# Attention pairs, sample group and output projection of a hybrid decoder layer in another order, on eight cores

### What does this kernel compute?

```python
def dilated_branch_prompt(q, k, v, rel_bias, window, dilation):
    ...
    s = jnp.einsum('brnqhe,brnkhe->brnhqk', qb, kk, preferred_element_type=jnp.float32) * E ** -0.5
    ...
    s = jnp.where(valid[None, None, :, None], s + bias, NEG_BIG)
    m = jnp.max(s, axis=-1, keepdims=True)
    p = jnp.exp(s - m)
    l = jnp.sum(p, axis=-1, keepdims=True)
    o = jnp.einsum('brnhqk,brnkhe->brnqhe', p, vv.astype(jnp.float32)) / jnp.transpose(l, (0, 1, 2, 4, 3, 5))
    ...

def trunk_layer(...):
    z = rmsnorm(x, g_mix) @ w_in
    ...
    attn_out = attn_fn(heads(aq), ak, av)
    ...
    mix = jnp.concatenate([attn_out.reshape(B, S, ATTN_WIDTH), mlstm_out.reshape(B, S, MLSTM_WIDTH),
                           hgrn_out.reshape(B, S, HGRN_WIDTH)], axis=-1)
    x = x + mix.astype(x.dtype) @ w_out
    u = rmsnorm(x, g_ffn) @ w_up
    x = x + jnp.square(jax.nn.relu(u)) @ w_down
```

### What was edited?

The step list is reordered: scores of pair 0 go ahead of the last query slot, the masks of the first four heads are added earlier, the sample group's query blocks are built pair by pair, its steps are spread over the pairs, and the products of the heads with `w_out` (k = 4 to 7) are made two column blocks at a time between and behind the pairs. Products of pairs 0 to 2 (k = 0 to 2) become a step of their own behind pair 3's last transpose, and only k = 3 is left in `out_slot`. To free the PSUM banks, the pairs' values use bank 6 alone, the sample group's later steps bank 7, and the eight outputs of `w_out` share banks 0 to 2. The loads of the `w_out` chunks are asked for in other places. Sizes and arithmetic stay.

```diff
--- before.py
+++ after.py
@@ -1548,12 +1548,16 @@
         def _(pool):
 
             pool.wait_ge(on("level_scores"), 4)
-            slot_done(pool, own_at("aq", 3))
             pool.memset(qblk, 0.0).then_inc(on("sample_operands"), 1)
+
+        @part("q_blocks", "pool")
+        def _(pool, hp):
+            slot_done(pool, own_at("aq", hp))
             pool.wait_ge(on("sample_operands"), 1)
-            for hp in range(4):
-                for h2 in range(2):
-                    ins = pool.tensor_copy(qblk[HALF[h2], hp, h2 * NT:(h2 + 1) * NT], qT[HALF[h2], hp, P:OWN])
+            if hp >= 2:
+                pool.wait_ge(on("mask_ready"), 4)
+            for h2 in range(2):
+                ins = pool.tensor_copy(qblk[HALF[h2], hp, h2 * NT:(h2 + 1) * NT], qT[HALF[h2], hp, P:OWN])
             ins.then_inc(on("sample_operands"), 1)
 
         MAIN_TILE, REST_TILE = (1, 3, 4, 6), (2, 2, 5, 5)
@@ -1561,10 +1565,13 @@
         @part("attn_scores", "pe")
         def _(pe, a):
             if a == 0:
-                pe.wait_ge(on("hgrn_done"), 2)
-                slot_done(pe, len(SLOTS) - 1)
+                pe.wait_ge(on("scores_masked"), 8)
+                slot_done(pe, slot_at("ak", 0, 2))
+                slot_done(pe, own_at("aq", 0))
             else:
                 pe.wait_ge(on("biased"), 2 * a)
+                slot_done(pe, slot_at("ak", 3, 2))
+                slot_done(pe, own_at("aq", a))
             for h2, pt in enumerate(HALF):
                 pe.matmul(PS[:, 2 + h2, 0:P], qT[pt, a, 0:P], newest_first(kT[pt, a, 0:P]), start=True, stop=True)
             for h2, pt in enumerate(HALF):
@@ -1580,8 +1587,8 @@
         def _(pool, half):
 
             if half == 0:
-                pool.wait_ge(on("sample_operands"), 2)
                 pool.wait_ge(on("key_bias_in"), 80)
+            pool.wait_ge(on("sample_operands"), (3, 5)[half])
             pool.wait_ge(on("bias_rows_in"), (half + 1) * NBIAS)
             for h in range(4):
                 ins = pool.tensor_tensor(G[half][:, h, P:NCOL], G[half][:, h, P:NCOL], mask, ALU.add)
@@ -1638,13 +1645,13 @@
             if a == 0:
                 pe.wait_ge(on("heads_mixed"), 1)
                 pe.wait_ge(on("values_sorted"), 16 * 9)
-            if a >= 2:
-                pe.wait_ge(on("attn_mixed"), a - 1)
+            if a:
+                pe.wait_ge(on("attn_mixed"), a)
             for h2 in range(2):
                 pe.wait_ge(on(("weights_copied_act", "weights_copied_dve")[h2]), a + 1)
                 h = 2 * a + h2
                 at, hs = slice(64 * h2, 64 * h2 + 64), slice(8 + 64 * h, 8 + 64 * h + 64)
-                o, w = PS[:, 6 + a % 2, at], PT[h2]
+                o, w = PS[:, 6, at], PT[h2]
                 pe.matmul(o, w[:, 0:P], vown[:, 64 * h:64 * h + 64], start=True, stop=False, skip_group_check=True)
                 pe.matmul(o, w[:, P:2 * P], va[:, 0, hs], start=False, stop=False, skip_group_check=True)
                 for r in range(4):
@@ -1663,18 +1670,18 @@
             dve.wait_ge(on("head_out"), a + 1)
             if a >= 2:
                 dve.wait_ge(on("values_T"), a - 1)
-            dve.tensor_tensor(won[a % 2].rearrange("p (h e) -> p h e", h=2), PS[:, 6 + a % 2, 0:P].rearrange("p (h e) -> p h e", h=2),
+            dve.tensor_tensor(won[a % 2].rearrange("p (h e) -> p h e", h=2), PS[:, 6, 0:P].rearrange("p (h e) -> p h e", h=2),
                               rl[:, 2 * a:2 * a + 2].unsqueeze(2).to_broadcast([P, 2, E]), ALU.mult).then_inc(on("values_scaled"), 1)
 
         @part("attn_norm_T", "pe")
         def _(pe, a):
             pe.wait_ge(on("values_scaled"), a + 1)
-            pe.transpose(PS[:, 6 + a % 2, P:2 * P], won[a % 2], ident).then_inc(on("values_T"), 1)
+            pe.transpose(PS[:, 6, P:2 * P], won[a % 2], ident).then_inc(on("values_T"), 1)
 
         @part("attn_norm_T", "dve")
         def _(dve, a):
             dve.wait_ge(on("values_T"), a + 1)
-            dve.tensor_copy(mixT[:, a, 0:P].rearrange("p (m a b) -> p b a m", a=2, b=2), PS[:, 6 + a % 2, P:2 * P].rearrange("p (b a m) -> p b a m", a=2, b=2))\
+            dve.tensor_copy(mixT[:, a, 0:P].rearrange("p (m a b) -> p b a m", a=2, b=2), PS[:, 6, P:2 * P].rearrange("p (b a m) -> p b a m", a=2, b=2))\
                .then_inc(on("attn_mixed"), 1)
 
         @part("keys_out", "sync")
@@ -1687,9 +1694,9 @@
 
         @part("sample_scores", "pe")
         def _(pe):
-            pe.wait_ge(on("sample_operands"), 2)
+            pe.wait_ge(on("sample_operands"), 5)
             pe.wait_ge(on("key_bias_in"), 16 * 5)
-            pe.wait_ge(on("hgrn_done"), 2)
+            slot_done(pe, len(SLOTS) - 1)
             pe.wait_ge(on("cache_in"), 16)
             for n, n1 in ((0, HALF_KEYS), (1, HALF_KEYS - NT)):
                 pe.matmul(PS[:, n, 0:HALF_KEYS], rexp, keyrows[:, n * HALF_KEYS:(n + 1) * HALF_KEYS],
@@ -1732,17 +1739,18 @@
         @part("sample_T", "pe")
         def _(pe):
             pe.wait_ge(on("sample_weights"), 1)
+            pe.wait_ge(on("heads_mixed"), 1)
             for k in range(8):
                 r = P if k < 7 else NT
-                t = pe.matmul(PS[0:r, 1, 32 * k:32 * k + 32].rearrange("p (a r) -> p a r", a=4), ps_[:, k * P:k * P + r],
+                t = pe.matmul(PS[0:r, 7, 32 * k:32 * k + 32].rearrange("p (a r) -> p a r", a=4), ps_[:, k * P:k * P + r],
                               ident.rearrange("p (a r) -> p a r", r=32)[:, :, 0:2 * NT], start=True, stop=True)
             t.then_inc(on("sample_T"), 1)
 
         @part("sample_T", "dve")
         def _(dve):
             dve.wait_ge(on("sample_T"), 1)
-            dve.tensor_copy(pts[:, 0:7, :], PS[:, 1, 0:224].rearrange("p (k q) -> p k q", q=32))
-            dve.tensor_copy(pts[0:NT, 7, :], PS[0:NT, 1, 224:256]).then_inc(on("sample_copied"), 1)
+            dve.tensor_copy(pts[:, 0:7, :], PS[:, 7, 0:224].rearrange("p (k q) -> p k q", q=32))
+            dve.tensor_copy(pts[0:NT, 7, :], PS[0:NT, 7, 224:256]).then_inc(on("sample_copied"), 1)
 
         @part("sample_values", "pe")
         def _(pe):
...
@@ -1772,49 +1780,57 @@
             for hp in range(4):
                 for h2 in range(2):
                     at_ = 384 + hp * 32 + (2 * hp + h2) * NT
-                    ins = dve.tensor_copy(mixT[HALF[h2], hp, P:OWN], PS[HALF[h2], 1, at_:at_ + NT])
+                    ins = dve.tensor_copy(mixT[HALF[h2], hp, P:OWN], PS[HALF[h2], 7, at_:at_ + NT])
             ins.then_inc(on("sample_mixed"), 1)
 
 
+        @part("x_residual", "sync")
+        def _(sp):
+            sp.dma_start(xown, i_["x_own"]).then_inc(loaded("x_own", 0)[0], 16)
+
         @part("out", "sync")
-        def _(sp, n):
-
-            if n == 0:
-                sp.wait_ge(*used(M_OWN - 1))
-                sp.dma_start(xown, i_["x_own"]).then_inc(loaded("x_own", 0)[0], 16)
-            for m in range(M_OUT + 2 * n, M_OUT + 2 * n + 2):
-                load(sp, m)
+        def _(sp, m0, m1):
+            for m in range(m0, m1):
+                load(sp, M_OUT + m)
+
+        OUT_BANK = (0, 0, 0, 1, 1, 1, 2, 2)
 
         def out_product(pe, j, ks):
-            w = by_k(chunk(M_OUT + j))
+            w, b = by_k(chunk(M_OUT + j)), OUT_BANK[j]
             for k in ks:
-                mm = pe.matmul(PS[:, j // 2, j % 2 * OWN:(j % 2 + 1) * OWN], w[:, k], mixT[:, k, :], start=(k == 4 and j % 2 == 0),
+                mm = pe.matmul(PS[:, b, j % 3 * OWN:(j % 3 + 1) * OWN], w[:, k], mixT[:, k, :], start=(k == 4 and j % 3 == 0),
                                stop=(k == 3), skip_group_check=True)
             return mm
 
         @part("out_heads", "pe")
-        def _(pe, half):
-
-            if half == 0:
-                pe.wait_ge(on("sample_mixed"), 1)
-            else:
-                pe.wait_ge(on("biased"), H)
-            for j in range(4 * half, 4 * half + 4):
+        def _(pe, j0, j1):
+            pe.wait_ge(on("heads_mixed"), 1)
+            pe.wait_ge(on("sample_biased"), 1)
+            for j in range(j0, j1):
+                if OUT_BANK[j] == 2:
+                    pe.wait_ge(on("biased"), H)
                 pe.wait_ge(*loaded("w", M_OUT + j))
                 out_product(pe, j, range(4, KD))
+
+        @part("out_pairs", "pe")
+        def _(pe):
+            pe.wait_ge(on("sample_mixed"), 1)
+            pe.wait_ge(on("attn_mixed"), 3)
+            for j in range(KD):
+                out_product(pe, j, range(3))
 
         @part("out_slot", "pe")
         def _(pe, j):
             if j == 0:
                 pe.wait_ge(on("attn_mixed"), 4)
-            out_product(pe, j, range(4)).then_inc(on("out_psum"), 1)
+            out_product(pe, j, [3]).then_inc(on("out_psum"), 1)
 
         @part("out_slot", "dve")
         def _(dve, j):
             if j == 0:
                 dve.wait_ge(*loaded("x_own", 0))
-            dve.wait_ge(on("out_psum"), j // 2 * 2 + 2)
```

(34 more changed lines are left out.)

### What did one profiled run look like?

The page is one execution under the profiler, slowest core; times in us unless marked ns, Lnnn a source line. Parts: engine busy times, 40 slices in busy tenths (PEclk is TensorE's granted clock), DMA queues, the critical chain, the costliest instruction groups (busy, mean ns, idle before and its releaser), DMA issues.

```text
span 454.7 us, 8436 instructions; the slowest of 8 cores (446.7 to 454.7 us)
## 1 busy us (share of the span) xinstructions
PE 421.7 (93%) x3577; PEld 398.7 (88%) x3577; DVE 177.8 (39%) x451; ACT 123.3 (27%) x231; POOL 42.7 (9%) x89
## 2 busy tenths in 40 slices
PE   0999999989999999999978799899999999999994
PEld 0999989979999989988978683677999999999993
DVE  1774695832111583333688554522111100000105
ACT  3983435342120652231422021311110000000012
POOL 0540002000010110000240005100320000000000
PEclk9999999988999999999999996759999999999999
DMA  6993400040004732336355519998399999996001
GB/s 155 286 303 121 140 3 4 0 184 2 1 5 141 185 141 92 108 124 232 99 172 112 147 60 173 341 336 299 101 307 327 334 338 296 297 296 207 1 1 48
DMA packets 25866, 74.11 MB, mean 163 GB/s; under 512 B 4813, under 2 KB 9129, under 8 KB 25190
## 3 DMA queue, kind: packets, MB, share of 16 engines
q1 hardware_dynamic: 24902, 73.29, 51.6%
q0 software_dynamic: 640, 0.16, 0.3%
q10 hardware_dynamic: 288, 0.13, 0.1%
HBM read 70.62 MB, written 2.95 MB: 162 GB/s over the span
## 4 chain that ended last, share of the span: by engine, by line
PE 73%; DVE 12%; DMA 5%; ACT 5%; SPq 2%; issue 2%; DVEq 0%; ACTq 0%
PE PS L1854 13%; PE PS L1887 12%; PE PS L413 9%; PE PS L415 8%; PE PS L414 8%; PE PS L473 5%; DMA wv_raw<-in_wv 4%; PE PS L1791 3%; DVE hgrn_scores L1398 2%; SPq L572 1%; ACT wv_high L642 1%; PE PS L1617 1%; DMA ring<-in_w 1%; SPq L576 1%; DVE squares_sum L711 1%
## 5 line engine op out<-in xcount | busy, mean ns | idle before, releaser
L413 PE MATMUL PS<-wv_high,x_low 128*128 128x384 f32 (+1 forms) x168 | 56.2, 334 | 2.8 <-DVE wv_low L646 2.0
L415 PE MATMUL PS<-wv_high,x_high 128*128 128x384 f32 (+1 forms) x168 | 54.8, 326 | 0.0
L414 PE MATMUL PS<-wv_low,x_high 128*128 128x384 f32 (+1 forms) x168 | 54.8, 326 | 0.0
L1854 PE MATMUL PS<-x_scaled,weights 128*128 128x132 f32 x400 | 48.9, 276 | 0.0
L1869 DVE TENSOR_TENSOR hidden<-hidden_relu 128x132 f32<-128x132 f32 x32 | 9.5, 297 | 99.7 <-ACT hidden_relu L1862 99.7
L1854 PEld LDWEIGHTS PS<-x_scaled,weights 128*128 128x128 f32 x400 | 46.8, 190 | 0.0
L415 PE MATMUL PS<-x_high,ring_high 128*128 128x384 f32 (+1 forms) x144 | 46.0, 319 | 0.0
L414 PE MATMUL PS<-x_low,ring_high 128*128 128x384 f32 (+1 forms) x144 | 45.8, 318 | 0.0
L1887 PE MATMUL PS<-hidden,weights 128*128 128x132 f32 x368 | 45.1, 276 | 0.0
L473 PE MATMUL PS<-x_own,ring 128*128 128x132 f32 (+1 forms) x320 | 40.0, 278 | 4.6 <-DVE keys L529 2.2
L1887 PEld LDWEIGHTS PS<-hidden,weights 128*128 128x128 f32 x368 | 43.2, 190 | 0.0
(11 more groups left out here) (409 smaller groups left out, 677.3 us busy)
## 6 DMA issues: line engine op xcount, KB each, us to landing
weights<-in_w SPq DMA_DIRECT2D x56, 512.0 KB, 8.4
ring<-in_w SPq DMA_DIRECT2D x30, 512.0 KB, 4.4
x_raw<-in_x SPq DMA_DIRECT2D x8, 514.0 KB, 11.2
late_slot<-in_w SPq DMA_DIRECT2D x8, 512.0 KB, 8.3
wv_raw<-in_wv SPq DMA_DIRECT2D x2, 1536.0 KB, 25.8
ak_slot<-in_w SPq DMA_DIRECT2D x4, 512.0 KB, 4.8
cache_keys_T<-in_cache_k_T SPq DMA_DIRECT2D x1, 1792.0 KB, 7.7
cache_values<-in_cache_v SPq DMA_DIRECT2D x1, 1792.0 KB, 10.1
```

The source lines that it names most:

```text
L413: pe.matmul(out, ll, rh, start=(n == 0), stop=False)
L414: pe.matmul(out, lh, rl_, start=False, stop=False)
L415: mm = pe.matmul(out, lh, rh, start=False, stop=(n == len(terms) - 1))
L1854: mm = pe.matmul(PS[:, f % 2, 0:OWN], w[:, k], xg2[:, k, :], start=(k == 0), stop=(k == KD - 1))
```

### How fast was the old version?

| what | value |
|---|---|
| median of three runs | 451.78 us |
| the profiled execution, its own time | 456.52 us |
| its span, slowest core (core 3) | 454.7 us |
| spans of the eight cores | 446.7 to 454.7 us |
| mean granted TensorE clock, core 3 / core 7 | 0.965 / 0.977 |
| TensorE busy, share of the span | 421.7 us, 93% |
| VectorE, ScalarE, GpSimd busy | 177.8, 123.3, 42.7 us |
| bytes moved by DMA | 74.11 MB, mean 163 GB/s |

### What happened to the run time?

New time over old: 1.011, so slower.

The changed kernel takes 457.62 us (median of four runs, 455.66 to 458.73) against 450.85 us of the kernel before (448.54 to 452.88): ratio 1.011, 95% interval 1.006 to 1.017. It is slower by about 1.1% (the quotient of the two medians is 1.015; the text goes by the smaller figure), where 448.5 us were forecast. In a second set of runs the same pair gave 1.013 (1.007 to 1.018). The measure is the slowest core; averaged over all eight cores, the span in that second set is 450.4 us after and 446.6 us before, so it isn't one unlucky core. Runs in which one die ran at a lower clock than the other, or which took over 1.5% longer than the fastest run of their kernel, are left out of every ratio and mean here.

A forecast was written before the change was run, and what follows sets the result against it. TensorE was taken to bound the stage where the change acts, so only idle time and clock could be won: 451.8 - 1.9 (idle) - 1.4 (clock) = 448.5 us, range 444.5 to 452.5.

The forecast's parts named there:

- the loads cost nothing: First w_out chunks asked for about 7 us earlier, ten MLP chunks ahead while their places are refilled: no cost.
- hidden work: Scores, head products and attention products moved behind TensorE's four short waits of 0.7, 0.5, 1.7 and 0.5 us.
- The idle terms: TensorE's 3.4 us of waits between 272 and 331 us on core 3, less 1.5 us of new waits: 1.9 us gained.
- The new wait at the first transposes: Exp of pair 0 comes behind the head norms' square root and two table loads, TensorE having only slot aq3: 1 us.
- The scaling of x behind the last products: ScalarE scales eight blocks of x, ending at 3.9 us; w_up wants its last block at 3.5 us: 0.5 us lost.
- The clock: Dense head products between the pairs may shorten the low-clock stretch; a quarter of two cores' 5.5 us difference, 1.4 us gained.
- The strongest way to the other side: Low clock covers moved head products, costing 3.7 us; new waits eat the idle gain: 455 us; slower by over 1%: 0.08.

### Why was the prediction wrong?

**What it said.** TensorE bounds the stage; idle time gains 1.9 us net and the granted clock 1.4 us; the loads cost nothing; 448.5 us. Measured: 457.62 us, ratio 1.011 to the time before, so slower and not faster.

**The step that failed: the loads cost nothing.** It looked at the chunks that were moved ahead (w_out earlier, enough MLP chunks in store) and not at what they were moved ahead of. Two smaller loads are wanted sooner than any w_out chunk: the bias rows of heads 4 to 7, needed by pair 2, and the sample group's cache values. With 2 MB in front the bias rows were issued more slowly (6.5 us for the ten loads instead of 5.0, on the average of the cores) and landed later after their issue (median 5.7 to 8.6 us by core instead of 3.3 to 7.3): the mask additions that wait for them start 14.7 to 20.6 us behind the last key slot instead of 11.1 to 15.5 us. VectorE stands ahead of pair 2's bias pass, in which it adds these rows to the scores, the copy of pair 0 into `mix_T` stands behind it in VectorE's queue, and TensorE waits up to 5.8 us for that copy. **This is the main cause of the slow-down:** with the bias rows asked for first and the cache values ahead of the last four w_out chunks, and all of the new compute order kept, the kernel goes from 1.013 to 0.989 of the time before, each against the kernel before in its own set of runs; its median goes from 458.53 to 450.65 us, by 1.7%. With the bias rows alone put first it is 1.0075, since then the cache values, 18.5 to 23.0 us in flight, hold TensorE for up to 7.0 us.

**The releaser that the trace names is not where the delay starts.** The line of waits names a DVE copy into `mix_T`, and the new rule of one shared PSUM bank stands right there. With the bias rows asked for first and the bank still shared, the wait is 0.4 us on every core. With that copy put ahead of the bias pass and the loads left as changed, the wait for the bank vanished and 1.5 to 3.4 us came back at the sample group's transposes on the four cores with the latest masks. The rule does have a share: the mean wait over the cores was 3.3 us with the copy behind the bias pass and 1.3 us with it ahead. Only following the wait back by VectorE, GpSimd and the DMA to the issue order finds it.

**The new order also wanted the masks sooner.** With only the loads moved in the kernel before (the four chunks and, beyond the change, the residual ahead of the bias rows), the mask additions were 5.9 us later on average and TensorE waited no more than 2.3 us for them, since pair 2's bias pass comes at 19.5 us or later there and at 16.8 us in the new order. The prediction counted the compute that moves forward as hidden work, and not the deadlines that move forward with it.

**The idle terms held.** 3.4 us of waits were read on core 3; six cores had 2.6 us and one 3.7 us, with a gap of 1.1 us for which the trace names no releaser: 2.8 us on the average. With both loads mended 0.9 us is left on seven of eight. The new wait at the first transposes was put at 1 us and is 0.5 us. The scaling of x behind the last products was put at 0.5 us (the end at 3.9 us less the need at 3.5 us is 0.4) and is 0.5 us: the part behind the stage grew from 124.7 to 125.2 us. Net that is 2.8 - 0.95 - 0.5, about 1.4 us, where 1.9 us were put.

**The clock.** 1.4 us were put, a quarter of the difference between two cores. The sign came out, the size stays open between 0.8 and 3 us. With both loads mended the granted clock over 270 to 330 us is 0.94 on seven cores and 1.00 on one, where the profiled execution of the kernel before has 0.91 on five and 0.80 to 0.94 on the rest: means of 0.95 and 0.90, 3 us of 60. But that execution took 456.52 us, longer than each of the four timed runs of its kernel. Over the whole span and all compared runs the mean clock is 0.981 with both loads mended, 0.975 in the kernel before in the same set of runs and 0.980 in the kernel before in the earlier set, which gives 2.8 or 0.8 us of 450.

In the changed kernel long waits go with a lower clock. In its profiled execution the three cores that wait 0.4 to 1.7 us at pair 1's values have 0.91 to 0.94 over 270 to 330 us, and the five that wait 3.7 to 5.8 us have 0.89; run once more it had 0.91 to 0.94 at waits of 1.0 to 1.4 us and 0.86 to 0.89 at 4.8 to 6.1 us. On the slowest core the clock was 1.00 until TensorE stood still for 4.4 us, and 0.50 in the ten microseconds behind, and its stage took 56.4 us, against 49.8 us on the core that waited 0.4 us: there the wait cost more than its length. That is no rule: with the bias rows alone put first a core with a wait of 5.1 us kept 0.94 and took 53.7 us for the stage, 4.0 us more than one without a wait, and in the kernel before with only the loads moved the core that waited 2.3 us had 0.97.

The strongest way to the other side in the prediction, the low clock on the moved products of the heads, was put at 455 us, near the measured time, but it isn't what happened. In the kernel with both loads mended these products are where the change put them, and the stage takes 49.4 us on the average of the cores, against 54.0 us before; in the changed kernel one of their four groups met the low clock on the slowest core and took 0.7 us longer than the others.

**The sum without the failed step.** 450.9 us before, less 1.4 us of idle time and 0.8 to 3 us of clock, gives 446.5 to 448.7 us, or 0.990 to 0.995; the kernel with both loads mended measured 0.989 (0.983 to 0.995) beside the kernel before. How large the gain of the compute order is remains uncertain, as the kernel before took 455.44 us in that set and 451.65 us in the earlier one, listed under the same chip: the 450.65 us with both loads mended are 1.1% or 0.2% less. The first is clear of the spread and the second is not; 0.7% was forecast. The load order cost 1.7 to 2.4%, more than either, and turned the sign.

The Trainium skill, page "DMA: Bandwidth & Descriptors", section "Queues, rings and completion order", says that on each DMA engine the descriptors of a queue are consumed in ring order. By that rule a small load issued behind 2 MB waits for them, and the trace agrees: the median bias load lands 5.7 to 8.6 us after its issue, by core, in the changed kernel, and 2.6 to 5.4 us in the same kernel with the bias rows asked for first.

### What carries over to other kernels?

When loads are moved forward in a queue whose engines are busy, list what they overtake and when each of those is first needed; here the moved chunks came in time and the loads behind them paid. When compute is moved forward, move the small inputs it reads (masks, bias rows, a cache) ahead of the bulk weights first. And follow a new wait back through every engine to the issue that is late before blaming the buffer that it names.

### What did the runs show of the hardware?

Issuing itself took longer behind large loads: the ten bias loads took SyncE 4.8 to 6.1 us by core in the kernel before, 5.8 to 7.3 us behind four chunks in the changed kernel, and 5.8 to 9.1 us in the kernel before with only the loads moved. With the bias rows first in the changed kernel they took 4.6 to 6.2 us. The same queue order gives different lateness on cores with the same program: in the changed kernel the second mask addition starts at 14.7 us on one core and at 20.6 us on another, and since the time is that of the slowest core, the kernel pays for the worst. What sets that spread stays open. The kernel before, run again some seven minutes later under the same chip number, was 0.8% slower (455.44 us instead of 451.65 us) with a mean granted clock of 0.975 instead of 0.980, so differences of that size are safe only between runs of one set.
